# Two row stages of a decoder block, with memory products two tiles later and the halo tile fourth

## The chip, the cores and the metric

The kernel runs on all 8 cores of one Trainium2 chip. Each core works alone on half of one sequence of the batch (4 sequences of 4096 rows, two cores for each); no core waits for another. The metric is the device time of the slowest core in microseconds (us).

## The reference, cut to what matters

The block has three sublayers, each followed by a layer norm over the sum with its input. The change touches the end of the first, all of the second and the start of the third.

```python
def _memory_cross_attention(x, mem, wq, wkv, wo):
    q = _heads(jnp.einsum('bsd,dc->bsc', x, wq), XATTN_HEADS, XATTN_HEAD_DIM)
    k, v = jnp.split(jnp.einsum('bmd,dc->bmc', mem, wkv), 2, axis=-1)
    ...
    p = jax.nn.softmax(logits, axis=-1)
    o = jnp.einsum('bhqm,bhmd->bhqd', p.astype(v.dtype), v)
    return jnp.einsum('bsc,cd->bsd', _merge(o), wo)

x = _layer_norm(ALPHA * x + mix, ln1_g[l], ln1_b[l])     # first sublayer, mix = _hybrid_mixer(...)
xa = _memory_cross_attention(x, mem, xa_wq[l], xa_wkv[l], xa_wo[l])
x = _layer_norm(ALPHA * x + xa, ln2_g[l], ln2_b[l])
x = _layer_norm(ALPHA * x + _conv_ffn(x, ...), ln3_g[l], ln3_b[l])
```

D_MODEL is 1024, the memory has 256 rows, there are 4 cross-attention heads of 256, and D_FF is 2816.

## The kernel before, in words

The program has two parts. `mix` computes the hybrid mixer and leaves its output, transposed, in the tile `A` (128 partitions, 8 chunks of 128 channels, 4 segments of 514 columns: 512 own rows and 2 rows of halo in front of each) and in `Ah` (the 8 halo rows). A barrier of all engines (L351 and L352 in the order of instructions) ends it. `post`, the part that is changed, does all the rest. Each engine has its own hand-written instruction stream there (`pe`, `act`, `dve`, `pool`, `sp`, from L1675 on for PE); what one engine needs of another it waits for with a semaphore, and the order of the code is the order on the engine.

**First row stage (ln = 0).** There are 17 row tiles: tile 0 is the halo (8 rows), tiles 1 to 16 have 128 rows each. For tile t PE computes the output projection (`pe_rows`, L1636: 2 halves of 512 columns, 8 matmuls each). DVE adds the residual from `xin` (`dve_res`, L1878), forms the negative mean (L1882), multiplies by the gain (`dve_gain`, L1894) and, after the statistics of ScalarE (`act_stat`, L1748 to L1753), applies scale and shift (`dve_shift`, L1904), always in the order res(t), shift(t-1), gain(t). ScalarE then casts the tile to bf16 in `xb` (`act_cast`, L1760), PE transposes it (`pe_turn`, L1646), and ScalarE copies it into `XT` (`act_turned`, L1767). PE transposes tile t-2 behind the rows of tile t.

Beside that, 16 memory products (`pe_memory`, L1588: K and V of the memory, transposed, 8 matmuls of 256 columns each) stand in PE's stream: product t behind the rows and the transposition at tile t, so the first one behind the halo tile. Their weights come as slabs of 256 KB through 4 buffers `WU` that the queue of POOL loads (`load_slab`, L1512); `memb`, the memory itself, is loaded by the same queue ahead of slab 0 (L1549). The input tiles `xin` (2 buffers, L1520) and the gains `gb` (L1515) come through the queue of SP. ScalarE casts product t-1 ahead of the statistics of tile t (`act_memory`, L1794). At tiles 9 and 10 PE forms the first head's keys times query weight (`pe_keys_by_query`, L1603).

```python
for t in range(NT):
    pe_rows(e, 0, t, NCH, A, W)
    if t >= 2:
        pe_turn(e, 0, t - 2)
    ...
    if t < 16:
        pe_memory(e, t)
```

**Attention.** For each of 4 heads and 5 blocks of 411 or 412 columns (`HB`), PE computes scores (L1660), ScalarE their exponential (L1802), PE the column sums two blocks later (`pe_denominators`, L1671), ScalarE their inverse (L1813, L1816) and DVE the scaling of `A` (`dve_scaled`, L1940). Values times output weight (`pe_values_by_out`, L1619, to `VW` by DVE, L1934) stand at blocks 2 and 3 of heads 0 to 2; for head 3 they stand behind all scores.

**Second row stage (ln = 1).** The same row code runs on `A` and `VW`, tiles 0 to 16 in that order. The residual is tile t of `X1`. The result goes to a scratch tensor in memory (`x2s`, L1528) and, transposed, to `XT`.

**Third sublayer.** PE computes the up projection (L1686) block by block, DVE and ScalarE convolve and gate, POOL multiplies into `H`, which lies over the tiles of `X1`; then comes the down projection.

All PE results of these stages share 6 PSUM banks that a ring deals out in program order (`ring.next`): a group of matmuls waits until the bank that was dealt six groups before has been read. Two further banks (`turned`) take the transpositions.

Of the kernel before, what the change touches and what calls it, by code (L numbers as in the profile page):

```python
# [12 lines left out]
NCH = 8  # L13
# [345 lines left out]
def build_program():  # L359
# [20 lines left out]
    with ExitStack() as es:  # L380
# [1046 lines left out]
        def post(A, W):  # L1427

            QB5 = [(411 * b, 411 if b < 4 else TP - 411 * 4) for b in range(5)]
            NT = 17  # L1430
# [61 lines left out]

            HB = [(h, b) for h in range(4) for b in range(5)]
# [20 lines left out]
            def sp(e):  # L1514
# [8 lines left out]
                for t in range(1, NT):  # L1523
# [3 lines left out]
                    e.wait_ge(*xn.past(1, t, 0))  # L1527
# [20 lines left out]
            def pool(e):  # L1548
# [3 lines left out]
                for i in range(NFT):  # L1552
                    for j in range(5):
# [11 lines left out]
                        if j == 0:  # L1565
# [3 lines left out]
                            if i < NT:  # L1569
                                e.wait_ge(*cast.past(1, i))  # L1570
# [53 lines left out]
            def pe_rows(e, ln, t, nk, src, wgt):  # L1624
                for half in range(2):
                    i, before = ring.next(res, ln, t, half, tag="y")
# [11 lines left out]
                    mm.then_inc(*y_ps(ln, t, half))  # L1638

            def pe_turn(e, ln, t):  # L1640
                r0, n = rows(t)
# [48 lines left out]
            def pe(e):  # L1690
                for t in range(NT):
# [49 lines left out]
            def act_stat(e, ln, t):  # L1741
                n = rows(t)[1] if ln < 2 else 128
# [12 lines left out]
            def act_cast(e, ln, t):  # L1755
                n = rows(t)[1]
# [3 lines left out]
                e.activation(out=xb[t % 2][0:n, :], in_=X1[t][0:n, :], func=AF.Copy).then_inc(*cast(ln, t))  # L1760

            def act_turned(e, ln, t):
                n = rows(t)[1]
                e.wait_ge(*t_ps.past(ln, t))
                src = turned[t % 2][:].rearrange("p (c n) -> p c n", n=128)[:, :, 0:n]
                if t:
                    e.activation(out=XT[:, :, cols(t)], in_=src, func=AF.Copy).then_inc(*xt(ln, t))  # L1767
                    return
# [4 lines left out]
                else:  # L1773
                    e.activation(out=XT[:, :, 0:2], in_=src[:, :, 0:2], func=AF.Copy)
                e.activation(out=dst[:, :, 1:4, 0:2], in_=src[:, :, 2:8].rearrange("p c (j q) -> p c j q", q=2),
                             func=AF.Copy).then_inc(*xt(ln, t))
# [293 lines left out]
```

## Time and profile before

| what | us |
|---|---|
| median of 3 runs of the kernel before | 1412.32 |
| lowest and highest of these runs | 1406.99, 1624.79 |
| the profiled execution, its own time | 1407.13 |
| its span (first to last instruction of the slowest core, core 7) | 1405.6 |
| spans of all cores | 1393.7 to 1405.6 |

The profile records one execution. Times in it are counted from the first instruction of the core that is shown, core 7 where nothing else is said. A row of a timeline gives the start, the length, engine, line, operation, written tile and read tiles, shapes and the number of instructions that were merged; in brackets stand the idle time of the engine ahead of the row and what ended it.

### The profile page before, as it was taken

How to read it: one execution, taken by the hardware profiler on the slowest of the kernel's cores; microseconds unless marked ns; L12 is line 12 of the kernel's file. 1: busy time of each engine (PE TensorE's matmuls, PEld its weight loads, DVE VectorE, ACT ScalarE, POOL GpSimd, SP SyncE). 2: the span in 40 equal slices, each digit the busy share in tenths (PEclk: the TensorE clock that was granted, in tenths of full speed). 3: DMA queues.
4: the chain of work that ended last, by engine and by line, in shares of the span. 5: the costliest groups of instructions: out<-in, count | busy, mean ns of one | idle time of the engine just before them, and what ended most of it. 6: DMA issues, size and time to landing. Idle time of an engine off the chain costs nothing.

```text
span 1405.6 us, 32943 instructions; the slowest of 8 cores (1393.7 to 1405.6 us)
## 1 busy us (share of the span) xinstructions
PE 1308.6 (93%) x10709; PEld 751.8 (53%) x10709; DVE 936.9 (67%) x1808; ACT 842.0 (60%) x1301; POOL 335.3 (24%) x372
## 2 busy tenths in 40 slices
PE   2899999999999999998499998999999999999997
PEld 1565656655655566555255554445555555554443
DVE  1677775776667756774288555988888888854434
ACT  0267776776677776887267654886666666641111
POOL 1212331322123321221111010005555444420000
PEclk9999999999999999998799999999999999999999
DMA  9742532632533313303466330334444221213343
GB/s 144 117 74 38 86 59 37 111 62 45 90 60 73 63 32 61 62 2 62 110 158 161 83 61 16 130 141 76 76 76 76 46 46 31 46 46 111 100 120 105
DMA packets 30963, 108.67 MB, mean 77 GB/s; under 512 B 3688, under 2 KB 4072, under 8 KB 25680
## 3 DMA queue, kind: packets, MB, share of 16 engines
q0 software_dynamic: 20704, 69.61, 30.1%
q1 hardware_dynamic: 10096, 36.95, 7.9%
q8 instruction: 94, 1.54, 0.4%
q14 instruction: 69, 0.57, 0.1%
HBM read 159.37 MB, written 16.78 MB: 125 GB/s over the span
## 4 chain that ended last, share of the span: by engine, by line
PE 47%; DMA 1%; issue 1%; ACT 1%; DVE 1%; DVEq 0%; POOL 0%; ACTq 0%; POOLq 0%
PE pp L1686 14%; PE pp L1636 12%; PE ps L1686 7%; PE ps L1636 6%; PE pp L1660 3%; DMA at_WU<-wslab 1%; PE ps L1646 1%; PE ps L1660 1%; PE pp L1588 1%; PE ps L1588 0%; PE pp L1603 0%; ACT at_junk L1748 0%; PE pp L1671 0%; DVE at_y L1878 0%; ACT at_xb L1760 0%
## 5 line engine op out<-in xcount | busy, mean ns | idle before, releaser
L976 ACT ACTIVATE sb_PT<-pp 128x1024 bf16<-128x1024 f32 x256 | 251.1, 1021 | 105.2 <-PE pp L688 104.5
L1686 PE MATMUL pp<-at_XT,at_WU 128*128 128x413 bf16 (+1 forms) x1168 | 210.9, 338 | 0.9 <-DVE at_TA L1959 0.9
L1577 POOL TENSOR_TENSOR at_H<-at_TG,at_TA 128x411 bf16<-128x411 f32 (+1 forms) x110 | 116.4, 1058 | 240.7 <-ACT at_TG L1835 240.6
L1686 PEld LDWEIGHTS pp<-at_XT,at_WU 128*128 128x128 bf16 x1168 | 113.8, 98 | 91.6 <-issue 1.3
L780 PE MATMUL ps<-sb_WA,at_xb 128*128 128x256 bf16 x1024 | 123.7, 275 | 1.9 <-DVE sb_oh L1285 0.5
L1959 DVE SCALAR_TENSOR_TENSOR at_TG<-pp,sb_pp,at_TG 128x411 f32<-128x411 f32 (+1 forms) x146 | 93.6, 641 | 34.0 <-ACT at_TG L1827 34.0
L721 PE MATMUL ps<-sb_Vw,sb_PT 128*128 128x65 bf16 x2048 | 103.7, 195 | 8.8 <-DVE sb_On L1348 5.9
L721 PEld LDWEIGHTS ps<-sb_Vw,sb_PT 128*128 128x128 bf16 x2048 | 85.8, 98 | 48.6 <-issue 30.5
L1686 PE MATMUL ps<-at_XT,at_WU 128*128 128x413 bf16 (+1 forms) x592 | 109.8, 338 | 0.0
L780 PEld LDWEIGHTS ps<-sb_WA,at_xb 128*128 128x128 bf16 x1024 | 97.3, 99 | 20.4 <-issue 7.4
L1636 PE MATMUL pp<-at_WD,at_H 128*128 128x512 bf16 x484 | 105.4, 379 | 0.0
L688 PE MATMUL pp<-sb_QT,sb_KT 64*128 64x512 bf16 (+3 forms) x640 | 103.3, 374 | 2.2 <-ACT sb_PT L976 1.7
L1959 DVE SCALAR_TENSOR_TENSOR at_TA<-pp,sb_pp,at_TA 128x411 f32<-128x411 f32 (+1 forms) x146 | 92.9, 636 | 5.4 <-ACT at_TA L1827 5.4
L1748 ACT ACTIVATE at_junk<-at_yo,at_st 128x1024 bf16<-128x1024 f32 x16 | 18.4, 1151 | 121.1 <-DVE at_st L1882 121.1
L638 POOL TENSOR_TENSOR sb_Sbf<-sb_Sal,sb_el 128x512 bf16<-128x512 f32 (+1 forms) x48 | 42.6, 896 | 196.9 <-DVE sb_Sal L1274 196.7
L1686 PEld LDWEIGHTS ps<-at_XT,at_WU 128*128 128x128 bf16 x592 | 57.7, 98 | 45.8
L1827 ACT ACTIVATE at_TG<-pp,sb_pp 128x411 f32<-128x411 f32 (+1 forms) x73 | 50.8, 696 | 48.4 <-PE pp L1686 48.4
L1512 POOL DMA_DIRECT2D at_WU<-wslab x76 | 41.5, 549 | 157.5 <-PE pp L1588 52.2
L1636 PEld LDWEIGHTS pp<-at_WD,at_H 128*128 128x128 bf16 x484 | 47.3, 98 | 57.1
L980 ACT ACTIVATE sb_PT<-pp,sb_Bk 128x512 bf16<-128x512 f32 (+3 forms) x128 | 57.9, 529 | 25.5 <-PE pp L696 25.4
L1748 ACT ACTIVATE at_junk<-at_y,at_st 128x1024 bf16<-128x1024 f32 (+1 forms) x34 | 39.1, 1151 | 40.9 <-DVE at_st L1882 40.8
L790 PE MATMUL ps<-at_xb,sb_WB 128*128 128x512 bf16 x256 | 61.4, 385 | 1.9 <-DMA sb_WB<-winB 0.8
(261 smaller groups left out, 2479.2 us busy)
## 6 DMA issues: line engine op xcount, KB each, us to landing
at_xb<-xP POOLq DMA_DIRECT2D x32, 1024.0 KB, 10.4
at_WU<-wslab POOLq DMA_DIRECT2D x76, 256.0 KB, 4.7
at_xin<-xn SPq DMA_DIRECT2D x16, 512.0 KB, 4.3
x2s<-at_X SPq DMA_DIRECT2D x16, 512.0 KB, 2.6
at_xo_in<-x2s SPq DMA_DIRECT2D x16, 512.0 KB, 5.3
out<-at_xo SPq DMA_DIRECT2D x15, 512.0 KB, 3.7
at_WD<-w_down POOLq DMA_DIRECT2D x22, 256.0 KB, 4.2
sb_WB<-winB POOLq DMA_DIRECT2D x4, 1024.0 KB, 17.4
```

Source lines behind the costliest of these rows:

```text
L688: mm = e.matmul(ps[i[x]][:, 0:512 - off], KT[p % 2][r, 128 * kt:128 * kt + 128], QT[n % 2][r, off:512], start=True, stop=not diag)
L721: mm = e.matmul(ps[4 + x][:, 65 * q:65 * q + 65], PT[t % (NPT // 2)][:, x, 128 * q - off:128 * q - off + 128], v[:, x, :], start=(s == 0), ...
L780: mm = e.matmul(pt[:, 256 * t:256 * t + 256], x_of(n, k)[:, c, 256 * half + 128 * t:256 * half + 128 * t + 128], WA[p % 2][:, c, 128:384], ...
L790: mm = e.matmul(pt[:, :], WB[p % 2][:, c, 0:128], x_of(n, k)[:, c, :], start=(c == 0), stop=(c == NCH - 1))
L976: e.activation(out=P[:].rearrange("p x n -> p (x n)"), in_=pairs[t % 2][:], func=AF.Exp, scale=0.125).then_inc(*p_exp(t, 1))
L980: e.activation(out=P[:, x, 0:512 - off], in_=ps[2 * (t % 2) + x][:, 0:512 - off], func=AF.Exp, scale=0.125, bias=Bk[j][:, kt, 2 * p + x:2 ...
L1577: e.tensor_tensor(out=H[:, i, 411 * j:411 * j + m], in0=TG[k][:, 0:m], in1=TA[k][:, 0:m], op=ALU.mult).then_inc(*gated(i, j))
L1636: mm = e.matmul(ps[i][0:n, :], lhsT, wgt[:, c, half * 512:(half + 1) * 512], start=(c == 0), stop=(c == nk - 1))
L1660: mm = e.matmul(ps[i][:, 0:w], G[h][:, c, mt * 128:(mt + 1) * 128], XT[:, c, c0:c0 + w], start=(c == 0), stop=(c == NCH - 1))
L1686: mm = e.matmul(ps[k][:, 0:w], WU[n % 4][:, c, :], XT[:, c, 411 * j:411 * j + w], start=(c == 0), stop=(c == NCH - 1))
L1748: e.activation(out=junk[0:n, :], in_=yb[0:n, :], func=AF.Square, bias=s[0:n, 2:3], accum_out=s[0:n, 3:4]).then_inc(*stat("sq", ln, t))
L1959: e.scalar_tensor_tensor(out=buf[:, 0:m], in0=ps[ring.of.get(("u", i, j, br), 0)][:, c0:c0 + m], scalar=pp[:, cw:cw + 1], in1=buf[:, 0:m], ...
```

## The change

It makes four moves and changes no computation.

- The memory product m stands behind row tile m + 2 in place of row tile m; products 14 and 15 both stand behind tile 16. ScalarE's casts follow (two of them behind its row loop), and the first head's keys times query weight move from tiles 9, 10 to tiles 11, 12.
- Head 3's values times output weight stand at blocks 2 and 3 of head 3, as for the other heads.
- The second row stage takes its tiles in the order 1, 2, 3, 0, 4, 5, ... 16 on all engines. The first three need only the first block of columns of the scaled `A`.
- The sums of the last block (head 3, block 4) stand behind the rows of the first tile of that stage.

```diff
+            def memory_units(t):
+
+                return range(max(0, t - 2), t - 1 if t < NT - 1 else 16)
+
+            def tile(ln, k):
+
+                return (1, 2, 3, 0)[k] if ln == 1 and k < 4 else k
...
             def pe(e):
...
-                    if t == 0:
-                        e.wait_ge(*mem_in.past())
-                    if t < 16:
-                        pe_memory(e, t)
-                    if t in (9, 10):
+                    for m in memory_units(t):
+                        if m == 0:
+                            e.wait_ge(*mem_in.past())
+                        pe_memory(e, m)
+                    if t in (11, 12):
                         for q in range(2):
-                            pe_keys_by_query(e, 0, 2 * (t - 9) + q)
+                            pe_keys_by_query(e, 0, 2 * (t - 11) + q)
...
-                    if h < 3 and b in (2, 3):
+                    if b in (2, 3):
                         pe_values_by_out(e, h, b - 2)
                 pe_denominators(e, *HB[18])
-                pe_values_by_out(e, 3, 0)
-                pe_values_by_out(e, 3, 1)
-                pe_denominators(e, *HB[19])
                 e.wait_ge(*vw_sb.past(3, 1, 1))
-                for t in range(NT):
+                for k in range(NT):
+                    t = tile(1, k)
...
-                    pe_rows(e, 1, t, NCH, A, VW)
-                    if t >= 2:
-                        pe_turn(e, 1, t - 2)
+                    pe_rows(e, 1, k, NCH, A, VW)
+                    if k == 0:
+                        pe_denominators(e, *HB[19])
+                    if k >= 2:
+                        pe_turn(e, 1, k - 2)
...
             def act_norm(e, ln):
                 for t in range(NT):
-                    if ln == 0 and 1 <= t < 17:
-                        act_memory(e, t - 1)
+                    if ln == 0:
+                        for m in memory_units(t - 1):
+                            act_memory(e, m)
                     act_stat(e, ln, t)
...
+                if ln == 0:
+                    for m in memory_units(NT - 1):
+                        act_memory(e, m)
                 act_cast(e, ln, NT - 1)
...
             def dve(e):
...
-                    if h < 3 and b in (2, 3):
+                    if b in (2, 3):
                         dve_values_by_out(e, h, b - 2)
-                dve_values_by_out(e, 3, 0)
                 dve_scaled(e, *HB[18])
-                dve_values_by_out(e, 3, 1)
                 dve_scaled(e, *HB[19])
                 dve_norm(e, 1)
```

DVE still begins its second row stage with a wait for the last scaled block, head 3 block 4 (`scaled.past(3, 4)` in `dve_res`), and SP stores the tiles to `x2s` in the new order.

The first place is PE's stream behind the barrier. `W,sb_Ah` are the halo rows, `W,sb_A` the rows of the other tiles, `at_memb` marks a memory product, `at_xb` a transposition. Before:

```order
L1636 MATMUL pp<-W,sb_Ah 8x512 x16
L1588 MATMUL pp<-at_memb,at_WU_13715 128x256 x8
L1636 MATMUL pp<-W,sb_A 128x512 x8
L1636 MATMUL ps<-W,sb_A 128x512 x8
L1588 MATMUL ps<-at_memb,at_WU_13716 128x256 x8
L1636 MATMUL pp<-W,sb_A 128x512 x16
L1646 MATMUL ps<-sb_cst,at_xb_13701 128x8 x8
L1588 MATMUL pp<-at_memb,at_WU_13717 128x256 x8
```

Now:

```order
L1648 MATMUL pp<-W,sb_Ah 8x512 x16
L1648 MATMUL pp<-W,sb_A 128x512 x16
L1648 MATMUL ps<-W,sb_A 128x512 x16
L1658 MATMUL ps<-sb_cst,at_xb_13701 128x8 x8
L1599 MATMUL pp<-at_memb,at_WU_13715 128x256 x8
L1648 MATMUL pp<-W,sb_A 128x512 x16
```

Two row tiles now stand between the halo tile and the first memory product, and the transposition of the halo tile stands ahead of that product.

The second place is PE's stream from the last scores to the second row stage. `at_G` marks scores, `sb_ones` column sums, `at_VmT` values times output weight, `at_VW` rows of the second stage. Before:

```order
L1660 MATMUL pp<-at_XT,at_G_13706 128x412 x16
L1671 MATMUL pp<-sb_A,sb_ones 128x411 x2
L1671 MATMUL ps<-sb_A,sb_ones 128x411 x2
L1619 MATMUL ps<-at_WU_13717,at_VmT 128x512
...
L1671 MATMUL pp<-sb_A,sb_ones 128x412 x2
L1636 MATMUL ps<-at_VW,sb_Ah 8x512 x16
L1636 MATMUL pp<-at_VW,sb_A 128x512 x32
L1646 MATMUL ps<-sb_cst,at_xb_13701 128x8 x8
L1636 MATMUL ps<-at_VW,sb_A 128x512 x16
```

Now:

```order
L1672 MATMUL pp<-at_XT,at_G_13706 128x412 x8
L1683 MATMUL pp<-sb_A,sb_ones 128x411 x4
L1648 MATMUL pp<-at_VW,sb_A 128x512 x8
L1648 MATMUL ps<-at_VW,sb_A 128x512 x8
L1683 MATMUL ps<-sb_A,sb_ones 128x412 x2
L1648 MATMUL pp<-at_VW,sb_A 128x512 x32
L1658 MATMUL ps<-sb_cst,at_xb_13701 128x128 x8
L1648 MATMUL ps<-at_VW,sb_Ah 8x512 x16
```

The eight matmuls on `at_VmT` are gone from here (they stand inside the scores of head 3), the rows of tile 1 follow the sums of block 3 directly, the sums of the last block stand between tiles 1 and 2, and the halo rows stand fourth.

The third place is DVE's stream there. `sb_A<-sb_A` is the scaling, `at_VW` the cast of the values, `at_y` the first half of a row tile's work on the tile of `X1` that is named. Before:

```order
L1934 CAST at_VW<-ps 128x512
L1934 CAST at_VW<-pp 128x512
L1940 TENSOR_TENSOR sb_A<-sb_A,at_rd_13707 128x2x411
L1945 COPY sb_Ah<-sb_A 128x64
L1934 CAST at_VW<-pp 128x512 x2
L1940 TENSOR_TENSOR sb_A<-sb_A,at_rd_13708 128x2x412
L1878 SCALAR_TENSOR_TENSOR at_y_13699,at_st_13721<-at_X_0_13667,ps 8x512 x2
```

Now:

```order
L1957 TENSOR_TENSOR sb_A<-sb_A,at_rd_13707 128x2x411
L1962 COPY sb_Ah<-sb_A 128x64
L1957 TENSOR_TENSOR sb_A<-sb_A,at_rd_13708 128x2x412
L1895 SCALAR_TENSOR_TENSOR at_y_13699,at_st_13721<-at_X_1_13668,pp 128x512
L1895 SCALAR_TENSOR_TENSOR at_y_13699,at_st_13721<-at_X_1_13668,ps 128x512
```

The four casts to `VW` have left this place, and the first row tile is tile 1 with 128 rows.

## Rows read from the trace of the kernel before

**Rows 1.** The page: span, busy times, and one group of matmuls (its part 5).
```profile
span 1405.6 us, 32943 instructions; the slowest of 8 cores (1393.7 to 1405.6 us)
...
PE 1308.6 (93%) x10709; PEld 751.8 (53%) x10709; DVE 936.9 (67%) x1808; ACT 842.0 (60%) x1301; POOL 335.3 (24%) x372
...
L1636 PE MATMUL pp<-at_WD,at_H 128*128 128x512 bf16 x484 | 105.4, 379 | 0.0
```

**Rows 2.** Waits, 680 to 960 us: engine and line waited for, total, times, longest.
```profile
PE pp L1588 <- DMA at_WU<-wslab: 11.0, 2, 9.1
...
PE ps L1636 <- DVE at_VW L1934: 4.0, 1, 4.0
```

**Rows 3.** Timeline of PE at the first row stage: start, length, instructions, [idle before <-releaser].
```profile
683.30 5.17 PE L1636 MATMUL pp<-W,sb_Ah 128*8 128x512 bf16 x16 [5.02 <-PEq L351]
697.53 1.87 PE L1588 MATMUL pp<-at_memb,at_WU 128*128 128x256 bf16 x8 [9.07 <-DMA at_WU<-wslab]
...
709.22 0.35 PE L1646 MATMUL ps<-sb_cst,at_xb 8*128 8x8 bf16 x8
...
710.38 1.89 PE L1636 MATMUL pp<-W,sb_A 128*128 128x512 bf16 x8
...
715.16 3.62 PE L1636 MATMUL pp<-W,sb_A 128*128 128x512 bf16 x16
```

**Rows 4.** Transfers into at_xin: issues of 683.8 to 684.6 us, then the page, part 6.
```profile
L1520 SPq DMA_DIRECT2D at_xin<-xn x2: 357/421/485, 683.6 to 684.2; - x2
...
DMA to landing us min/median/max: 11.8/11.8/11.8
...
at_xin<-xn SPq DMA_DIRECT2D x16, 512.0 KB, 4.3
```

**Rows 5.** Timeline of DVE at the second row stage.
```profile
868.92 0.67 DVE L1878 SCALAR_TENSOR_TENSOR at_y<-at_X,ps 8x512 f32<-8x512 f32 x1 [1.46 <-PE ps L1636]
...
871.22 0.67 DVE L1878 SCALAR_TENSOR_TENSOR at_y<-at_X,pp 128x512 f32<-128x512 f32 x1
...
872.47 0.69 DVE L1878 SCALAR_TENSOR_TENSOR at_y<-at_X,pp 128x512 f32<-128x512 f32 x1 [0.57 <-PE pp L1636]
...
875.85 0.67 DVE L1878 SCALAR_TENSOR_TENSOR at_y<-at_X,pp 128x512 f32<-128x512 f32 x1
...
879.82 0.68 DVE L1878 SCALAR_TENSOR_TENSOR at_y<-at_X,ps 128x512 f32<-128x512 f32 x1
```

**Rows 6.** Timeline of PE at the second row stage.
```profile
859.02 0.51 PE L1671 MATMUL pp<-sb_A,sb_ones 128*128 128x412 bf16 x2
863.50 5.30 PE L1636 MATMUL ps<-at_VW,sb_Ah 128*8 128x512 bf16 x16 [3.97 <-DVE at_VW L1934]
...
880.53 0.61 PE L1646 MATMUL ps<-sb_cst,at_xb 128*128 128x128 bf16 x8
```

**Rows 7.** Timelines of ACT, then DVE, on the last softmax denominators.
```profile
857.26 0.51 ACT L1813 ACTIVATE at_rd<-pp 128x411 f32<-128x411 f32 x1
...
859.96 0.52 ACT L1813 ACTIVATE at_rd<-pp 128x412 f32<-128x412 f32 x1 [0.51 <-PE pp L1671]
...
858.51 1.02 DVE L1940 TENSOR_TENSOR sb_A<-sb_A,at_rd 128x822 bf16<-128x822 bf16 x1 [2.12 <-ACT at_rd L1816]
```

**Rows 8.** Windows of core 7 (last columns: clock, DMA share, GB/s); timeline, window of core 6.
```profile
693.00:694.00 1.00, 0.00 (x0) 0.00 (x0) 0.27 (x1) 0.99 (x2) 0.00 (x0) 0.65 1.15 223
703.00:704.00 1.00, 1.00 (x5) 0.46 (x4) 0.61 (x2) 0.00 (x0) 0.00 (x0) 0.73 0.48 82
...
687.75 1.87 PE L1588 MATMUL pp<-at_memb,at_WU 128*128 128x256 bf16 x8 [3.46 <-DMA at_WU<-wslab]
...
686.00:687.00 1.00, 0.00 (x0) 0.00 (x0) 0.79 (x1) 0.99 (x2) 0.00 (x0) 0.93 1.12 209
```

**Rows 9.** Timeline of PE after the last row tile of the first stage.
```profile
779.78 0.61 PE L1646 MATMUL ps<-sb_cst,at_xb 128*128 128x128 bf16 x8
...
784.20 0.61 PE L1646 MATMUL ps<-sb_cst,at_xb 128*128 128x128 bf16 x8 [1.03 <-ACT at_xb L1760]
```

More of the change, by code:

```diff
@@ L1522, in sp @@
                 e.dma_start(out=gb[:], in_=lnp[2:4, :].partition_broadcast(128)).then_inc(*gb_in(1))
-                for t in range(1, NT):
+                for k in range(NT):
+                    t = tile(1, k)
+                    if t == 0:
+                        continue
                     r0, n = rows(t)
@@ L1569, in pool @@
                             if i < NT:
-                                e.wait_ge(*cast.past(1, i))
+                                e.wait_ge(*cast.past(1, [tile(1, k) for k in range(NT)].index(i)))
                             elif i < 21:
@@ L1622, in pe_values_by_out, with pe_rows @@
                     mm.then_inc(*vw_ps(h, mt, half))
-            def pe_rows(e, ln, t, nk, src, wgt):
+            def pe_rows(e, ln, k, nk, src, wgt):
+                t = tile(ln, k)
                 for half in range(2):
-                    i, before = ring.next(res, ln, t, half, tag="y")
+                    i, before = ring.next(res, ln, k, half, tag="y")
                     if before:
@@ L1637, in pe_rows @@
                                       start=(c == 0), stop=(c == nk - 1))
-                    mm.then_inc(*y_ps(ln, t, half))
+                    mm.then_inc(*y_ps(ln, k, half))
             def pe_turn(e, ln, t):
-                r0, n = rows(t)
+                n = rows(tile(ln, t))[1]
                 if t >= 2:
@@ L1710, in pe @@
                             pe_keys_by_query(e, h + 1, 2 * b + q)
-                    if h < 3 and b in (2, 3):
+                    if b in (2, 3):
                         pe_values_by_out(e, h, b - 2)
                 pe_denominators(e, *HB[18])
-                pe_values_by_out(e, 3, 0)
-                pe_values_by_out(e, 3, 1)
-                pe_denominators(e, *HB[19])
                 e.wait_ge(*vw_sb.past(3, 1, 1))
-                for t in range(NT):
+                for k in range(NT):
+                    t = tile(1, k)
                     if t:
@@ L1741, in act_stat @@
             def act_stat(e, ln, t):
-                n = rows(t)[1] if ln < 2 else 128
+                n = rows(tile(ln, t))[1] if ln < 2 else 128
                 s = st[t % 2]
@@ L1755, in act_cast @@
             def act_cast(e, ln, t):
-                n = rows(t)[1]
+                n = rows(tile(ln, t))[1]
                 if t >= 2:
@@ L1857, in dve_res @@
             def dve_res(e, ln, t):
-                n = rows(t)[1] if ln < 2 else 128
+                n = rows(tile(ln, t))[1] if ln < 2 else 128
                 s = st[t % 2]
@@ L1866, in dve_res @@
                         e.wait_ge(*scaled.past(3, 4))
-                    r = X1[t]
+                    r = X1[tile(ln, t)]
                 else:
@@ L1885, in dve_gain @@
             def dve_gain(e, ln, t):
-                n = rows(t)[1] if ln < 2 else 128
+                n = rows(tile(ln, t))[1] if ln < 2 else 128
                 yb = (y if ln < 2 else yo)[t % 2]
-                dst = X1[t] if ln < 2 else xo[t % 2]
+                dst = X1[tile(ln, t)] if ln < 2 else xo[t % 2]
                 if t == 0:
@@ L1897, in dve_shift @@
             def dve_shift(e, ln, t):
-                n = rows(t)[1] if ln < 2 else 128
-                dst = X1[t] if ln < 2 else xo[t % 2]
+                n = rows(tile(ln, t))[1] if ln < 2 else 128
+                dst = X1[tile(ln, t)] if ln < 2 else xo[t % 2]
                 e.wait_ge(*stat.past("rs", ln, t))
```

19 lines of the change are left out of this document (10 added, 9 removed).

## The prediction

> **What bounds the kernel now.** I read the page first. PE is busy for 1308.6 of 1405.6 us [rows 1], so time can only be won where PE stands idle on the path to the end, or where another engine sets its pace. Then I read the waits of the stages that the change touches. Two of the places that it rebuilds stand out: PE waited 9.07 us for the first slab of memory weights and 3.97 us for DVE's casts of the last values [rows 2, 3, 6]. The timelines around them show what follows. The first one gives the length of the hole and the time that PE then takes to come back to its pace. The second shows that the second row stage is paced by DVE: its row tiles begin 4.63 (with 0.57 of waiting) and then 3.97 us apart [rows 5], while one tile costs PE 3.45 for the rows and 0.45 for the transposition. So in the first stage I count on PE, in the second on DVE.
>
> Prices at full clock: 16 row matmuls last 3.62 with a last one of 0.379, so one follows another after 0.216 and 16 take 3.45; in the same way a full transposition of 0.61 takes 0.45 [rows 1, 3, 6]. Eight products of 256 columns take half of that per matmul, 0.87. The transposition of the halo tile takes 0.28 (1.16 from 709.22 to 710.38 less one memory product of 0.87) [rows 3].
>
> **Part 1, memory products two tiles later.** Halo rows end at 683.30 + 5.17 = 688.47. Tiles 1 and 2 then need only `A`, the weights and four fresh banks, and take 2 x 3.45, up to about 695.3. The 9.07 us hole is filled there. What is late next is the transposition of the halo tile, which now stands ahead of the first memory product. It needs ScalarE's cast of tile 0, which stands behind the statistics of tile 1, which need DVE's first look at tile 1. DVE needs tile 1's input for that: issued at 684.2, it took 11.8 us, so it is there at 696.0 [rows 4]. Before the change this was hidden, as tile 1's rows came later still. From DVE's start on a tile to PE's transposition of the tile ahead of it the second stage shows 875.85 to 880.53, 4.68 us [rows 5, 6]. So PE transposes the halo tile at 700.7, after a new hole of 5.4 us. By then memory and slab 0 have landed (PE used them at 697.53).
>
> Compare the point at which rows 0 to 2, the transposition of tile 0 and products 0 to 2 are done. Before it is 710.38 [rows 3]. After it is 700.7 + 0.28 + 3 x 0.87 = 703.6 at full clock (products 1 and 2 are still owed there and cost the same 0.87 later). The clock does not stay full: in the hole of 9.07 it fell from 2.4 to 1.2 GHz in the window from 693 us, after PE had stood for nearly 5 us, and rose in the window from 703 us [rows 8]. The work from 697.53 to 710.38 took 12.85 where 3 x 0.87 + 2 x 3.45 + 0.28 = 9.79 are due, so the slow clock cost 3.06. On core 6 a hole of 3.46 sufficed: PE stopped at 684.29 and the clock fell in the window from 686 us [rows 8]. Behind the hole of 3.97 the halo rows took 5.30 for 3.62, a cost of 1.68 [rows 6]. So I take the loss after the new hole as 1.7 to 3.1, middle 2.4: part 1 gives 710.38 - 703.6 - 2.4 = 4.4, with bounds 3.7 and 5.1, and 6.8 if the clock held.
>
> From then on the order of rows, transposition and product repeats as before, shifted by two tiles; each slab still has four uses between its load and its need, and PE's cycle of 4.78 (710.38 to 715.16) is longer than DVE's work, so nothing new waits. The second wait on a slab, 11.0 - 9.07 = 1.9 us [rows 2], stays: it comes from the keys times query weight, which moved with the products. The casts of the products on ScalarE move by the same two tiles. SP's requests for tiles 3 and on leave earlier as DVE is earlier; they cost nothing while they land within the tile. POOL's queue for slabs 18 to 21 waits for products 12 to 15, of which the last two are now next to each other; the values of head 0, which need slabs 20 and 21, stand two blocks of scores and both last transpositions behind them.
>
> **The end of that stage.** Before, PE ran out of rows at 779.78 and, after the scores of the first block, waited 1.03 us for ScalarE's cast of tile 15 [rows 9]. Now products 14 and 15 (1.75 us) stand in between, so this wait is covered: 1.0. ScalarE has two casts more at that point, ahead of the cast of tile 16, which PE needs only behind another block of scores. Bounds 0 and 1.2.
>
> **Part 2, head 3's values forward.** The four pairs of matmuls cost PE the same 1.7 us inside head 3's scores as behind them; the other heads show the place. It clears the 3.97 us hole [rows 2, 6], for which the next limit is counted in part 3. The loads of slabs 30 and 31 wait for head 3's keys, far ahead.
>
> **Part 3, second row stage.** PE has all scores and values done at 859.02 as before (the last sums, which stood there, go behind tile 1) [rows 6]. Rows of tile 1 take it to 862.5; then come the last sums. From their start to ScalarE's first step it took 859.02 to 859.96, 0.94, and from that step to DVE's scaling 857.26 to 858.51, 1.25 [rows 6, 7]; so DVE scales at 864.7, for 1.02, and begins tile 1 at 865.8 (it may not begin sooner: it waits for this very block). Its second half follows 0.6 later, 866.4; the next tile's first half 2.30 after that (868.92 to 871.22), 868.7, its second half at 869.3, where 872.47 stood before [rows 5]. PE has tile 2 ready at 866.3. DVE is thus 3.2 us earlier, and as it sets the pace, the stage ends 3.2 earlier, unless PE falls behind once.
>
> It does so, I think. PE has tile 3 done at 869.7 and then waits for the first transposition, at 868.7 + 4.68 = 873.4: a hole of 3.7 us. Core 6 shows that 3.46 suffices for the clock to fall [rows 8]; the cost of such a fall is 1.68 [rows 6], on the halo rows, which are now fourth. At full clock they end at 873.4 + 0.45 + 3.45 = 877.3; DVE wants their second half at 869.3 + 2 x 4.0 = 877.3. So there is no slack, and 1.68 delays DVE by 1.7. I take 3.2 - 1.7 = 1.5, nearest to the rows with holes of this length, with bounds 1.2 (a costlier fall) and 3.2 (no fall).
>
> The Trainium skill bears on this, in TensorE: Matmul & The Clock Gate, section "Why this matters for your kernels": it says in its own table to leave no idle gaps between bursts of matmuls, as the clock returns to half rate. By that rule the hole of part 3 is paid for, as core 6's row says, and the sum is the one below; were the clock to ride through, the total would be 1.7 lower.
>
> **Sum.** 4.4 + 1.0 + 1.5 = 6.9 us. Against the profiled execution's own 1407.13 (span 1405.6 and 1.5 around it) this gives 1400.2. The median of the runs before is 1412.32 and their lowest 1406.99: the profiled one lies at the low end, and the spread between two ordinary runs is as large as the gain.
>
> **Rivals.**
>
> *The clock holds.* In both new holes the clock stays at 2.4 GHz: 6.8 + 1.0 + 3.2 = 11.0, 1396.1. For it speaks that the fall came only nearly 5 us into the long hole; against it core 6. 12%.
>
> *Tile 1's input is late.* The new loads share the chip's memory with the others, and if tile 1's input landed 4.4 later, at 700.4, part 1 gives nothing: 1404.6, the case in which the move does not do what it says. Against it: nothing that is queued before 691 us changes. 12%.
>
> *Tile 1's input is early.* The page has 4.3 us for a median transfer of this kind against the 11.8 here [rows 4]. If it took 4.3, it would be there at 688.5, the halo tile could be transposed at about 695, and both the hole and the slow clock would go: 9.07 + 3.06 in place of 4.4, 1392.5. The requests ahead of it (gains, memory, slabs) are untouched, so 5%. The Trainium skill, DMA: Bandwidth & Descriptors, section "Anatomy of one DMA", fits a transfer as 2 us and the bytes over 436 GB/s, an estimate of 3.2 us for these 512 KB; by it this rival would be the forecast. The row of 11.8 differs, as it stands behind others in the same engines.
>
> *Slower: the clock stays down in the second row stage.* There PE is idle for a little at each tile, since DVE sets the pace. If the clock, once fallen in the hole of 3.7, stayed at 1.2 GHz, a tile would cost PE 2 x 3.45 + 0.5 = 7.4 against DVE's 4.0, 3.4 late each; from the third such tile on the gain of 6.9 is gone, and after five the time is 1400.2 + 17 = 1417.2. Before, the clock came back within the halo rows, 5.30 us [rows 6]. 3%.
>
> **Numbers.** Forecast 68%, the clock holds 12%, late input 12%, early input 5%, slower 3%. The range runs from 1393.0, which takes in the holding clock, to 1408.5, which takes in late input and the distance of an ordinary run from the profiled one. Two per cent, 28 us, is about what a measurement can tell here from no change; no case but the slower one's tail comes near it: faster 1%, within 97%, slower 2%.
>
> **What would show it.** In the profile after: no wait of PE behind the halo rows of the first stage; a hole of 5 to 6 us ahead of the halo tile's transposition, with ScalarE's cast as its releaser; no 1 us wait ahead of tile 15's transposition; DVE's first row tile of the second stage some 7 us behind the end of head 3's last scores and values (859.02 to 865.8); a hole of 3 to 4 us ahead of that stage's first transposition and slow halo rows behind it. A hole that is gone, a second wait on slabs, or a clock that stays down for whole tiles would prove me wrong.

## The result, and the profile after

The changed kernel took 1403.99 us at the median against 1410.26 for the kernel before, measured on the same chips: a ratio of 0.9958 with a 95% interval of 0.9948 to 0.9968. That is 5.9 us less (4.5 to 7.3), where 6.9 were forecast. In one of the ten runs of each kernel the cores of one die ran at a lower granted clock and took 1578.03 and 1624.79 us; the ratio leaves these two out, so it is not quite the quotient of the medians. The profiled execution took 1402.98 us, 4.15 less than the one of before. The profiled execution of before lies 3.1 us below its kernel's median and that of after 1.0 below, so this pair shows 2.1 us less than the medians do.

The page after, its span and busy times (the slowest core is now core 5):

```profile
span 1401.4 us, 32943 instructions; the slowest of 8 cores (1389.5 to 1401.4 us)
...
PE 1308.8 (93%) x10709; PEld 752.1 (54%) x10709; DVE 936.7 (67%) x1808; ACT 840.2 (60%) x1301; POOL 335.3 (24%) x372
```

The span is 4.2 us shorter than in [rows 1] and PE is busy for as long as before. So the change took idle time away and no work. The waits from 680 to 960 us, to be held against [rows 2]:

```profile
PE ps L1658 <- ACT at_xb L1772: 11.4, 10, 5.2
...
PE pp L1599 <- DMA at_WU<-wslab: 2.5, 1, 2.5
```

The wait of PE for slabs has shrunk from 11.0 to 2.5 us, and PE's 3.97 us wait for DVE's casts is gone. PE now waits 11.4 us at transpositions for ScalarE's cast, where it waited 2.5 us before. Two of these waits make up 8.9 of it, as the timelines show. PE at the start of the first row stage, to be held against [rows 3]:

```profile
683.62 5.04 PE L1648 MATMUL pp<-W,sb_Ah 128*8 128x512 bf16 x16 [5.02 <-PEq L351]
688.59 3.63 PE L1648 MATMUL pp<-W,sb_A 128*128 128x512 bf16 x16
692.05 3.62 PE L1648 MATMUL ps<-W,sb_A 128*128 128x512 bf16 x16
700.91 0.35 PE L1658 MATMUL ps<-sb_cst,at_xb 8*128 8x8 bf16 x8 [5.24 <-ACT at_xb L1772]
701.29 1.87 PE L1599 MATMUL pp<-at_memb,at_WU 128*128 128x256 bf16 x8
702.94 5.63 PE L1648 MATMUL pp<-W,sb_A 128*128 128x512 bf16 x16
...
709.73 3.62 PE L1648 MATMUL ps<-W,sb_A 128*128 128x512 bf16 x16
```

PE goes on without a break behind the halo rows; it waits 5.24 us for the cast of the halo tile. The product behind this hole takes 1.87 for 1.04 and the rows 5.63 for 3.62: the clock was down at 1.2 GHz. A window of one microsecond (busy times of PE, PEld, DVE, ACT, POOL, then the granted clock, the share of the DMA engines and GB/s) has the fall at the end of the hole; from 701 to 707 us the granted clock is 0.50, which is 1.2 GHz:

```profile
700.00:701.00 1.00, 0.09 (x4) 0.12 (x5) 0.29 (x1) 0.77 (x1) 0.00 (x0) 0.59 1.07 174
```

What started the chain that ends in that cast is DVE's wait for tile 1's input:

```profile
696.22 0.69 DVE L1895 SCALAR_TENSOR_TENSOR at_y<-at_xin,pp 128x512 f32<-128x512 f32 x1 [2.52 <-DMA at_xin<-xn]
...
701.90 0.69 DVE L1895 SCALAR_TENSOR_TENSOR at_y<-at_xin,ps 128x512 f32<-128x512 f32 x1 [1.61 <-DMA at_xin<-xn]
```

DVE begins tile 1 at 696.22, when its input lands. The input of tile 2 is late too, at 701.9, but on this core PE transposes tile 1 at 708.41 without a wait. This is the slowest core. On cores 1, 3, 4 and 7 of the same execution the hole ahead of the halo tile's transposition was only 0.74 to 2.29 us; on cores 0, 2, 5 and 6 it was 3.85 to 5.24.

Further on in this stage stands the one place that came out otherwise than I had taken it. Before, then after:

```profile
756.36 1.03 PE L1588 MATMUL pp<-at_memb,at_WU 128*128 128x256 bf16 x8 [1.98 <-DMA at_WU<-wslab]
757.23 3.62 PE L1636 MATMUL ps<-W,sb_A 128*128 128x512 bf16 x16
...
757.89 0.61 PE L1658 MATMUL ps<-sb_cst,at_xb 128*128 128x128 bf16 x8
761.01 1.30 PE L1599 MATMUL pp<-at_memb,at_WU 128*128 128x256 bf16 x8 [2.50 <-DMA at_WU<-wslab]
762.11 5.07 PE L1648 MATMUL pp<-W,sb_A 128*128 128x512 bf16 x16
```

This is the second slab wait, ahead of product 11. It is 2.50 us long, where it was 1.98, and behind it the product takes 1.30 for 1.03 and the rows 5.07 for 3.62. Two windows show why:

```profile
760.00:761.00 1.00, 0.00 (x0) 0.02 (x1) 1.00 (x2) 0.82 (x4) 0.00 (x0) 1.00 1.11 195
...
763.00:764.00 1.00, 1.00 (x4) 0.41 (x3) 0.00 (x0) 0.35 (x2) 0.39 (x1) 0.50 1.13 297
```

PE stands still at full clock at 760 us, and works at half of it, 1.2 GHz, at 763 us. At the end of the stage the 1.03 us wait of [rows 9] is gone: the scores of the first block are followed at once by the transposition of tile 15.

```profile
778.75 2.95 PE L1672 MATMUL pp<-at_XT,at_G 128*128 128x411 bf16 x16
781.54 0.61 PE L1658 MATMUL ps<-sb_cst,at_xb 128*128 128x128 bf16 x8
```

The second row stage, PE, to be held against [rows 6]:

```profile
856.20 1.89 PE L1648 MATMUL pp<-at_VW,sb_A 128*128 128x512 bf16 x8
...
859.65 0.51 PE L1683 MATMUL ps<-sb_A,sb_ones 128*128 128x412 bf16 x2
...
870.75 0.94 PE L1658 MATMUL ps<-sb_cst,at_xb 128*128 128x128 bf16 x8 [3.67 <-ACT at_xb L1772]
871.62 4.91 PE L1648 MATMUL ps<-at_VW,sb_Ah 128*8 128x512 bf16 x16
...
931.06 2.96 PE L1698 MATMUL pp<-at_XT,at_WU 128*128 128x413 bf16 x16
```

The rows of tile 1 follow the scores directly, the last sums stand behind them at 859.65, and the hole is now ahead of the first transposition: 3.67 us, with the transposition at 0.94 for 0.61 and the halo rows at 4.91 for 3.62 behind it. In a window inside these halo rows the granted clock is 0.50:

```profile
873.00:874.00 1.00, 1.00 (x4) 0.26 (x2) 1.00 (x1) 0.82 (x4) 0.00 (x0) 0.50 0.20 82
```

DVE there, to be held against [rows 5]:

```profile
863.12 0.69 DVE L1895 SCALAR_TENSOR_TENSOR at_y<-at_X,pp 128x512 f32<-128x512 f32 x1 [0.25 <-DVE sb_A L1957]
...
866.67 0.68 DVE L1895 SCALAR_TENSOR_TENSOR at_y<-at_X,pp 128x512 f32<-128x512 f32 x1
...
874.91 0.68 DVE L1895 SCALAR_TENSOR_TENSOR at_y<-at_X,ps 8x512 f32<-8x512 f32 x1 [0.80 <-PE ps L1648]
...
876.64 0.68 DVE L1895 SCALAR_TENSOR_TENSOR at_y<-at_X,ps 8x512 f32<-8x512 f32 x1 [1.04 <-PE ps L1648]
```

DVE starts the stage at 863.12, 6.9 us behind the end of PE's scores. The second half of the second tile stands 10.5 us behind it (13.45 before: 872.47 less 859.02), so DVE was 3.0 us earlier. Then it waits 0.80 and 1.04 us for the slow halo rows.

To add this up, two rows of before that were not shown yet are needed: the first scores, and the first up projection.

```profile
780.23 2.95 PE L1660 MATMUL pp<-at_XT,at_G 128*128 128x411 bf16 x16
...
935.06 2.96 PE L1686 MATMUL pp<-at_XT,at_WU 128*128 128x413 bf16 x16
```

| stretch on PE | before (core 7) | after (core 5) | gain |
|---|---|---|---|
| start of the first row stage to first scores | 96.93 | 95.13 | 1.8 |
| first scores to the end of scores and values | 78.79 | 77.45 | 1.3 |
| from there to the first up projection | 76.04 | 74.86 | 1.2 |

Together 4.3 us, the gain of this pair of executions to 0.2 (the stage began 0.3 later). The first line holds two parts: up to tile 4 the gain was 4.0 (27.85 for 31.86, with the two products that are still owed), and 2.2 of it were lost again at the second slab wait.

All eight cores can be compared in the same way. From the start of the first row stage to the first up projection they needed 245.4 to 251.8 us before, 249.1 on the mean, and 240.9 to 247.4 after, 244.0 on the mean: 5.1 us less. The part behind the first scores differs little between cores (154.5 to 154.8 us before, 152.2 to 153.4 after); the first row stage is where cores and executions differ.

### The profile page after: what moved, and what is told of

It reads as the page before. It is cut to its first block, busy times and chain, and to the rows that moved or that the text cites. A ratio compares the mean times of both kernels' runs of the same rounds, so it can differ in the third digit from the quotient of the medians.

```text
span 1401.4 us, 32943 instructions; the slowest of 8 cores (1389.5 to 1401.4 us)
## 1 busy us (share of the span) xinstructions
PE 1308.8 (93%) x10709; PEld 752.1 (54%) x10709; DVE 936.7 (67%) x1808; ACT 840.2 (60%) x1301; POOL 335.3 (24%) x372
## 4 chain that ended last, share of the span: by engine, by line
PE 45%; ACT 2%; DMA 1%; DVE 1%; issue 1%; DVEq 0%; ACTq 0%; SPq 0%; POOLq 0%
PE pp L1698 14%; PE pp L1648 11%; PE ps L1698 7%; PE ps L1648 5%; PE pp L1672 3%; PE ps L1672 1%; PE pp L1599 1%; PE ps L1658 1%; ACT at_junk L1760 1%; DMA at_xin<-xn 1%; ACT at_xb L1772 1%; DVE at_y L1895 1%; DMA at_WU<-wslab 0%; PE pp L1683 0%; PE ps L1630 0%
## 5 line engine op out<-in xcount | busy, mean ns | idle before, releaser
L769 PE MATMUL ps<-at_xb,sb_WA 128*128 128x512 bf16 x256 | 61.8, 387 | 1.3 <-DVE sb_Sal L1274 1.1
```

The lines of the kernel that those rows point to most:

```text
L769: mm = e.matmul(pt[:, :], WA[p % 2][:, c, 0:128], x_of(n, k)[:, c, :], start=(c == 0), stop=(c == NCH - 1))
```

## The experiments

All ratios are to the kernel before, taken on the same chip. The theory that they test: each new or longer hole costs its length and then once more the time at half clock; the gain of the memory products is partly lost at the second slab wait. Ten kernels were run.

### The two halves alone

The first kernel keeps the change of the memory products and keys, and undoes the rest (DVE's order for head 3's values too):

```diff
-                return (1, 2, 3, 0)[k] if ln == 1 and k < 4 else k
+                return k
...
-                    if b in (2, 3):
+                    if h < 3 and b in (2, 3):
                         pe_values_by_out(e, h, b - 2)
                 pe_denominators(e, *HB[18])
+                pe_values_by_out(e, 3, 0)
+                pe_values_by_out(e, 3, 1)
+                pe_denominators(e, *HB[19])
```

> The memory products and the first head's keys two tiles later, all else as before the change. My theory, from the trace of the changed kernel: the first row stage wins about 4.0 us up to tile 4 (the hole of 9.07 us becomes one of about 5.2 ahead of the halo tile's transposition, and the slow clock is paid in both), loses 2.2 again at the second slab wait (2.5 in place of 2.0 us, and there the clock falls: 5.07 for 3.62 on the next rows), and wins 1.3 at its end: 3.1 us in all, a ratio of 0.9978. Rival: the whole of the measured gain of 5.9 us comes from this stage, 0.9958, and the second stage gives nothing. A second rival: the hole only moves, and this part gives nothing: 0.9995 to 1.0005.

Measured: 0.9961 (0.9947 to 0.9975), 5.5 us (3.5 to 7.5). The forecast of 3.1 lies just outside the interval, and 0.9958 inside. In the profiled execution the stretches of its two slowest cores from the start of the stage to the first up projection were 251.0 and 248.1 us, against 251.8 and 250.9 on the two slowest cores of before, so the trace shows 0.8 to 2.8; on the mean of all eight cores it is 3.5 (245.6 for 249.1). This execution took 1407.65 us, 3.5 above the median of its kernel. Core 5, the slowest, had waited 3.97 us for the slab, with 7.00 from there to the next transposition in place of 4.32. How much this half wins depends on that wait, and one trace does not give its mean. The rival that the whole gain comes from here is not settled by this time alone; the next kernel speaks against it.

The second kernel is the other half: memory products and keys (on DVE too) at the tiles of before, with the new order of the second stage.

```diff
-                return range(max(0, t - 2), t - 1 if t < NT - 1 else 16)
+                return range(max(0, t), t + 1 if t < 16 else 16)
...
-                    if t in (11, 12):
+                    if t in (9, 10):
```

> Head 3's values forward, the second row stage in the order 1, 2, 3, 0 and the last sums behind its first tile; memory products and keys at the tiles of before. My theory: DVE starts the second stage 3.2 us earlier, but the hole of 3.7 us ahead of the first transposition lets the clock fall and holds DVE up by about 1.9: 1.2 us of gain, a ratio of 0.9991. Rival: the fall costs nothing as DVE sets the pace, 3.2 us, 0.9977. The wait on the second slab should be 1.1 to 2.0 us as before, with 3.62 for the rows behind it.

Measured: 0.9986 (0.9976 to 0.9995), 2.0 us (0.7 to 3.4). The theory's 1.2 is inside, the rival's 3.2 just inside too. The trace decides it: the hole ahead of the first transposition was 3.67 to 3.69 us on all eight cores, and the stretch from the first rows to the first up projection took 73.2 us on one of them and 74.7 to 75.8 on the other seven. That one core kept its clock, with halo rows of 3.62. The two halves add up to 7.5 us where the whole change gave 5.9; the intervals are wide enough for both. What the second stage takes without the fall, the next kernels show. One part of the expectation fell: the second slab wait was not 1.1 to 2.0 us but 1.6 to 3.05, although nothing in this half touches it, and on three cores the clock fell behind it. So it varies although its neighbourhood is unchanged.

### The second slab wait

Keys times query weight of the first head hold two slab buffers until they are done. Product 11 needs one of them. This kernel leaves the keys (on PE and DVE) at tiles 9 and 10 while the products stand two tiles later:

```diff
-                    if t in (11, 12):
+                    if t in (9, 10):
                         for q in range(2):
-                            pe_keys_by_query(e, 0, 2 * (t - 11) + q)
+                            pe_keys_by_query(e, 0, 2 * (t - 9) + q)
```

> The changed kernel, with the first head's keys times query weight left at tiles 9 and 10. Their two buffers of slabs then come free two tiles ahead of product 11, which needs one of them. My theory: the second slab wait (2.5 us) goes and with it the clock's fall behind it (1.7 us): 4.2 us less than the changed kernel, a ratio to the kernel before of about 0.993. Rival: the wait is set by DMA traffic and returns on another slab, or the clock's fall there is an accident of one profile and the wait alone is worth 2.0 to 2.5: 0.9942. If neither matters on the slowest core: 0.9958 as the changed kernel.

Measured: 0.9936 (0.9923 to 0.9949), 1399.88 us at the median. It is 3.1 us better than the changed kernel and the intervals only just meet. Both the theory's 0.993 (wait and fall) and the rival's 0.9942 (the wait alone) lie inside, so the time does not tell how much of it was the clock. The wait ahead of product 11 is gone on all cores. A shorter one appears at the keys themselves, as the rival had it, 0.4 to 1.8 us by core; the longest, on the slowest core:

```profile
739.89 1.03 PE L1614 MATMUL ps<-at_KmT,at_WU 128*128 128x256 bf16 x8 [1.77 <-DMA at_WU<-wslab]
740.76 3.62 PE L1648 MATMUL pp<-W,sb_A 128*128 128x512 bf16 x16
```

The rows behind it take 3.62, so the clock stays up. The wait thus came back on another slab, at a length at which it costs only itself.

The same wait was read on all eight cores of five kernels that have it (before, changed, both halves alone, and the one filled below). Of 40 waits 20 were shorter than 2.0 us, and behind none of them did product and rows take longer than 4.33 us. Of the 20 from 2.00 to 3.97 us, 13 were followed by 5.6 to 7.0 us in place of 4.32. Before, the eight waits were 1.11 to 2.04 and none was followed by a fall; after the change, they were 1.01 to 2.71, with four falls. The length alone does not decide it: a wait of 3.08 us (memory products alone, core 1) and one of 2.71 (changed, core 0) had no fall behind them.

| kernel | waits of 2.00 us or more, with a fall / all | longest |
|---|---|---|
| before | 0 / 1 | 2.04 |
| changed | 4 / 6 | 2.71 |
| memory products alone | 4 / 5 | 3.97 |
| second stage alone | 3 / 4 | 3.05 |
| changed, holes filled | 2 / 4 | 2.87 |

### What the clock costs

This kernel puts matmuls whose results nobody uses into the two holes, on the bank of the second transposition buffer. It computes everything that the changed kernel computes.

```diff
             def pe_turn(e, ln, t):
...
+                if t == 0:
+                    for c in range(24 if ln == 0 else 16):
+                        e.matmul(ps[7][:, :], A[:, c % NCH, 2:130], (W if ln == 0 else VW)[:, c % NCH, 0:512], start=True, stop=True)
                 e.wait_ge(*cast.past(ln, t))
```

> The changed kernel, with 24 matmuls of 512 columns ahead of the halo tile's transposition in the first row stage and 16 ahead of the first transposition in the second, into a PSUM bank that nobody reads then (their results are not used). They fill the two holes of about 5.2 and 3.7 us. My theory: what the holes cost beside their length is the clock, which falls to 1.2 GHz in them: 2.9 us in the first stage (1.87 for 1.04 and 5.63 for 3.62) and 1.9 us in the second, where the halo rows then take 3.6 in place of 4.9. Filled, the time is 4.7 us less than the changed kernel, a ratio to the kernel before of about 0.9925. Rival: DVE and the input transfers set the pace there, and the clock costs nothing: 0.9958; or the fill is too long on cores whose inputs land early and costs some us there without moving the slowest core.

Measured: 0.9938 (0.9921 to 0.9956), 2.8 us better than the changed kernel in the middle, with intervals that overlap a little; 4.7 had been expected, a ratio of 0.9925, which the interval also holds. PE of core 0, the slowest, first in the first stage, then in the second:

```profile
697.50 5.34 PE L1658 MATMUL ps<-W,sb_A 128*128 128x512 bf16 x23
702.77 0.35 PE L1661 MATMUL ps<-sb_cst,at_xb 8*128 8x8 bf16 x8
703.06 1.05 PE L1599 MATMUL pp<-at_memb,at_WU 128*128 128x256 bf16 x8
703.94 3.62 PE L1648 MATMUL pp<-W,sb_A 128*128 128x512 bf16 x16
...
870.08 0.61 PE L1661 MATMUL ps<-sb_cst,at_xb 128*128 128x128 bf16 x8 [0.23 <-ACT at_xb L1775]
870.61 3.62 PE L1648 MATMUL ps<-at_VW,sb_Ah 128*8 128x512 bf16 x16
```

The product takes 1.05 and the rows 3.62 behind the fill, and in the second stage the halo rows 3.62. From the first rows of that stage to the first up projection all eight cores need 73.2 us, against 74.8 to 75.9 in the changed kernel: 1.5 to 2.7 us is what the clock costs there, 1.6 on core 5. In the first stage the fill is not free: on core 0 it ran until 702.77, 18.2 us behind the start of the stage, against 17.3 for the idle wait on core 5 of the changed kernel; the fill has a fixed length and the hole has not. The second slab wait is still there, and on two of the three slowest cores of this trace the clock fell behind it. From the start of the stage to the first scores the mean of the eight cores is 91.1 us, against 91.4 in the changed kernel. So the price of the clock is shown in the second stage; in the first the fill keeps the clock up but is as long as the longest hole and longer than the others, and little is won on the mean.

With the keys left at tiles 9 and 10 as well:

> The changed kernel with both changes that helped: keys at tiles 9 and 10, and the two holes filled with matmuls whose results are not used. My theory: the clock's cost in the two holes (measured 0.9938 against 0.9958) and the slab wait with its fall (0.9936 against 0.9958) are separate losses on the same path, so they add: 0.9916 to the kernel before. Rival: they overlap, as a core that is ahead runs into the slabs' loads elsewhere (in the trace with the keys at 9 and 10 two cores waited 1.2 to 1.8 us for a slab at about 739 us): 0.993.

Measured: 0.9914 (0.9901 to 0.9927), as the theory of separate losses had it; the rival's 0.993 lies outside.

### DVE's start in the second stage

DVE waited at its first row tile for the last scaling, since the first `y` buffer lies over the softmax denominators. Here the first tile takes the other buffer and goes ahead of that scaling; the wait for it moves to the second tile (keys at tiles 9 and 10):

```diff
-                yb = (y if ln < 2 else yo)[t % 2]
+                yb = y[(t + ln) % 2] if ln < 2 else yo[t % 2]
...
                 dve_scaled(e, *HB[18])
+                dve_res(e, 1, 0)
                 dve_scaled(e, *HB[19])
-                dve_norm(e, 1)
+                dve_norm(e, 1, begun=True)
```

> The changed kernel with the keys left at tiles 9 and 10, and in the second row stage DVE works on the first row tile before the last scaling (the first tile takes the other y buffer, which does not lie over the softmax denominators). My theory: DVE is the limit there and waited for this scaling; it comes about 2 us earlier, the hole of 3.7 us ahead of the first transposition shrinks to about 1.9, and the clock does not fall in it: 3.5 us less than the kernel with the keys at 9 and 10 alone, a ratio to the kernel before of 0.991. Rival: the hole stays over 2 us and the clock falls all the same: 2 us less, 0.9922. Rival: PE sets the pace of that stage, nothing: 0.9936.

Measured: 0.9913 (0.9900 to 0.9926), 1396.7 us at the median: 3.2 us better than with the keys alone, with intervals that just overlap. The rival's 0.9922 is inside too; the trace decides. On the slowest core, core 3, DVE does the first tile ahead of the scaling:

```profile
859.22 0.69 DVE L1895 SCALAR_TENSOR_TENSOR at_y<-at_X,pp 128x512 f32<-128x512 f32 x1
...
861.31 1.02 DVE L1958 TENSOR_TENSOR sb_A<-sb_A,at_rd 128x824 bf16<-128x824 bf16 x1 [0.47 <-ACT at_rd L1833]
```

and PE's hole ahead of the first transposition shrinks to 1.60, with the halo rows at full clock:

```profile
868.13 0.61 PE L1658 MATMUL ps<-sb_cst,at_xb 128*128 128x128 bf16 x8 [1.60 <-ACT at_xb L1772]
868.67 3.62 PE L1648 MATMUL ps<-at_VW,sb_Ah 128*8 128x512 bf16 x16
```

All eight cores need 71.2 us from the first rows to the first up projection, 3.6 to 4.8 less than in the changed kernel. The theory holds in both its parts: the hole shrank (1.9 had been expected) and the clock stayed up behind it.

### The first hole

Two kernels (keys at 9 and 10) go at the hole ahead of the halo tile's transposition. One moves memory product 0 ahead of that transposition.

```diff
-                    if t >= 2:
+                    if t > 2:
                         pe_turn(e, 0, t - 2)
                     for m in memory_units(t):
...
                         pe_memory(e, m)
+                    if t == 2:
+                        pe_turn(e, 0, 0)
```

> The changed kernel with the keys left at tiles 9 and 10, and memory product 0 ahead of the halo tile's transposition. My theory: the product runs in the hole at about 698 us, when its slab lands, and cuts the hole of about 5.2 us into about 2.5 and 1.9; that is 0.9 us of work moved into it, and if the clock does not fall in the shorter holes 2.9 us more: a ratio to the kernel before of 0.9910 to 0.993. Rival: on cores where slab 0 lands behind the cast of the halo tile, the product holds the transposition up instead, and the slowest core loses: 0.994 or above.

Measured: 0.9927 (0.9913 to 0.9942), 1.3 us better in the middle than 0.9936, but the intervals overlap by most of their width. It can't be told from no effect, and in the traces the mean of the eight cores from the start of the stage to the first scores is 89.4 us, against 89.2 with the keys alone. The other holds the loads of memory and slabs back until tile 1's input is there:

```diff
             def pool(e):
+                e.wait_ge(*x_in[1].past(1))
                 e.dma_start(out=memb[:].rearrange("p c n -> p (c n)"), in_=memP).then_inc(*mem_in())
```

> The changed kernel with the keys left at tiles 9 and 10, and the load of the memory and of all slabs held back until tile 1's input has landed. It tells what made that input take 11.8 us. My theory: it shares the DMA engines with the memory's load; alone behind gains and tile 0's input it lands at about 688.5 on the slowest core, in place of 696, and the halo tile can be transposed behind tile 2 without a hole. The memory then lands about 4.5 us later, so PE waits for product 0 in place: about 3 to 5 us of hole there, a total within 1 us of the kernel with keys at 9 and 10 (0.993 to 0.994). Rival: the input's time is that of the memory of the chip, shared by cores, and stays near 11 us; then memory and slabs come 8 us later on top of it and the kernel is 6 us or more slower than with keys at 9 and 10 alone: 0.998 or above.

Measured: 0.9945 (0.9928 to 0.9961). PE of core 1, the slowest, and the landing time of tile 1's input there:

```profile
697.81 0.34 PE L1659 MATMUL ps<-sb_cst,at_xb 8*128 8x8 bf16 x8 [1.53 <-ACT at_xb L1773]
704.69 1.87 PE L1600 MATMUL pp<-at_memb,at_WU 128*128 128x256 bf16 x8 [6.54 <-DMA at_WU<-wslab]
...
DMA to landing us min/median/max: 5.7/5.7/5.7
```

The input lands 5.7 us behind its issue instead of 11.8 [rows 4]: it was the loads of the memory and the slabs that made it late, so its time is not that of a transfer as such. All eight cores hold these loads back at once, so this run does not tell whether the input shared the core's own DMA engines with them or the chip's memory with other cores' loads. The hole ahead of the halo tile's transposition shrinks to 1.5 us, and a hole of 6.54 us ahead of product 0 takes its place. The ratio is a little above the theory's 0.993 to 0.994 and its interval holds both; the rival's 0.998 is outside.

### Together

> Keys at tiles 9 and 10, DVE's first row tile of the second stage ahead of the last scaling, and the hole ahead of the halo tile's transposition in the first stage filled with 24 matmuls whose results are not used. My theory: the three losses lie one behind the other on PE's path, and the fill saves the clock's cost of 2 to 2.9 us in the first stage: a ratio to the kernel before of 0.990 (0.9913 for the first two alone). Rival: a core that is ahead in the first stage waits for slabs at about 735 us instead, and nothing is left of it: 0.9913.

Measured: 0.9909 (0.9892 to 0.9926). The edit is that of the early first tile with the 24 filling matmuls of the first stage.

> Keys at tiles 9 and 10, DVE's first row tile of the second stage ahead of the last scaling, and memory product 0 ahead of the halo tile's transposition. All work in it is needed. My theory: 0.9 us of work moved into the hole, as measured (0.9927 against 0.9936), on top of 0.9913: 0.9905. Rival: the product holds the transposition up on some core and the gain is nothing: 0.9913 or above.

Measured: 0.9911 (0.9890 to 0.9933). The edit is that of the early first tile with product 0 ahead of the transposition. Neither kernel can be told from the 0.9913 of the early first tile with the keys at 9 and 10. That version, 1396.7 us, does only needed work and beats both kernels of this case; what is left of the first hole could not be won clearly.

## Why the prediction was right, and where a step missed

The time, 1403.99, lies in the range and the sign is right. The single figure of 1400.2 was counted from the profiled execution, which lay 3.1 us below the median of its kernel; the gain is the fairer comparison, 5.9 (4.5 to 7.3) for 6.9. Step by step:

- **Part 1, the hole moves (forecast 4.4, bounds 3.7 and 5.1).** Right. PE began the halo tile's transposition 17.3 us behind the start of the stage (17.4 forecast), DVE started tile 1 at 696.22 (696.0), the hole was 5.24 (5.4). The clock cost 2.8 (2.4 forecast), the gain up to tile 4 was 4.0.
- **"The second wait on a slab ... stays".** This step failed. I took the wait as 1.9 and without consequence, since it moved with the products, although the same prediction named a second wait on slabs among the signs of being wrong. In the profiled execution it was 2.50 us for 1.98 and the clock fell behind it, 1.7 more: a term of 0 that measured 2.2. The wait varies between cores and executions (1.1 to 3.05 us where nothing of it was changed), so the change did not create it. After the change more cores were beyond 2.0 than before (6 for 1), but so were 4 with products and keys unmoved; whether the change lengthens it is open. Leaving the keys where they were removes wait and fall, and the kernel gets 3.1 us faster.
- **The end of the stage (forecast 1.0).** 1.3 in the stretch from the first scores on; the 1.03 us wait is gone.
- **Part 2 and 3 (forecast 3.2 for DVE's start less 1.7 for the clock, 1.5).** DVE was 3.0 earlier and was held up by 1.84 at the halo rows; PE's gain was 1.2. The hole was 3.67 (3.7). The filled kernel and the one with the early first tile show both halves of this term apart: 1.6 for the clock, 2.0 more for DVE's start.
- **Rivals.** The clock did not hold in either hole on the slowest cores. Tile 1's input came as before on the slowest core, neither late nor early. The clock came back within the rows behind each hole, so the slower case did not show.

The sum of the steps in the trace is 4.3, that of the forecast 6.9, and the runs show 5.9, with 4.5 and 7.3 as its bounds. That the trace shows less than the runs fits the place of the two profiled executions (3.1 and 1.0 us below their medians) and the mean of 5.1 over the eight cores. The rest of the way to 6.9 is the failed step, as far as is known; how much of it an average execution pays was not measured. That the time still lies in the range is owed to the width of the range and not to this step.

## What to carry to other kernels

A hole on PE is worth more than its length when the clock falls in it, and closing one hole opens the next at the next late input: follow the chain from that input to PE before counting the gain. When work is moved that shares buffers with other work, ask for each short wait nearby whether it can afford to grow by half a microsecond. And look for what an engine that sets the pace waits for at its first tile: here it was only the place of a buffer.

## What the runs showed of the hardware

- At the second slab wait TensorE's granted clock fell from 2.4 to 1.2 GHz in 13 of 20 waits of 2.00 to 3.97 us and in none of 20 shorter ones. In the second stage's hole of 3.67 to 3.69 us it fell on 15 of 16 cores of two kernels (74.7 to 75.9 us for the stretch, 73.2 on the one core where it held). The shortest hole with a fall that the prediction had was 3.46 us.
- The load of 512 KB for tile 1 took 11.8 us beside the loads of memory and slabs and 5.7 us with these held back on all cores, with the same requests ahead of it on its own queue. The Trainium skill, DMA: Bandwidth & Descriptors, section "Anatomy of one DMA", fits a transfer of POOL's queue as 2 us and the bytes over 436 GB/s. That is an estimate of 3.2 us for this size; this load is on SP's queue, and both measurements are longer.
- Matmuls whose results nobody reads kept the clock up: behind 24 of them the rows took 3.62 us where they took 5.63 behind the idle hole, and behind 16 of them the halo rows of the second stage took 3.62 on all eight cores.
